# Hybrid decoder layer on eight cores: another order in the prologue and in the final norms, and all sixteen MLP chunks stored in bf16 in the first period

## The diff under test

Only orders, the places of some transfers and the engine of some small steps change; the matmuls are the same. In the prologue the projections zf and zq of group 0 come as a block before the norms of group 1, and the plan's offsets there are given in microseconds, with `STEP` for one projection tile; the attention of group 0 has a set of offsets of its own and 14.0 between tiles. SyncE loads four small constants first, lnmix behind the first tile of x, lnmlp at `sq` of group 0, gfin in period 0, and copies the shifted caches, DRAM to DRAM, in periods 3 and 4. `EARLY` holds all sixteen MLP chunks. The final norm of a group is done in the next period: its sum of squares on VectorE (`n3d`), and one logarithm and one exponential on ScalarE for four tiles (`n3r`). The copies of n2b and the evictions of the first sq tiles pass from VectorE to ScalarE. `x` staging and the norms for the group after next lie some 6 units later in a period, and the scratch for software DMA descriptors is halved. Left out of the diff below are the moved evictions, the split of the decode caches' loads in two, a reordered loop of the decode attention, and small shifts of decode steps.

```diff
-EARLY = (8, 9, 10, 11, 16, 17, 20, 21)
+EARLY = tuple(range(8, 24))
...
 ATT = (("hf", 0.1), ("s0", 1.1), ("e0", 2.3), ("s1", 2.6), ("e1", 4.3), ("hs", 4.6), ("hq", 6.2), ("nz", 6.3),
-       ("hn", 7.2), ("hl", 8.2), ("pt", 8.3), ("ho", 9.7), ("pv", 10.4))
-
-
-def att_items(g, j, base):
-    return [(base + o, (k, g, j)) for k, o in ATT]
-
-
-def gate_items(g, base):
+       ("hn", 8.1), ("hl", 8.2), ("pt", 9.3), ("ho", 10.2), ("pv", 11.6))
+ATT0 = (("hf", 0.0), ("s0", 0.6), ("s1", 1.4), ("e0", 3.0), ("hs", 4.9), ("e1", 5.3), ("hq", 7.2), ("nz", 7.3),
+        ("hn", 7.9), ("hl", 8.0), ("pt", 9.3), ("ho", 9.4), ("pv", 12.0))
+STEP = 1.73
...
     pos = at
-    for kind in ("zf", "zq", "zg"):
-        for g in (0, 1):
-            for h in range(4):
-                ev.append((pos, (kind, g, h)))
-                if (kind, g) == ("zf", 0):
-                    ev += [(pos + 0.2, ("n1a", 1, h)), (pos + 0.4, ("n1s", 1, h)), (pos + 0.6, ("n1b", 1, h))]
-                pos += 1
-    ev += gate_items(0, pos - 0.5)
-    for kind, n in (("sq", 4), ("sk", 1), ("zi", 4), ("sv", 4)):
-        for i in range(n):
-            ev.append((pos, (kind, 0, i)))
-            pos += 1
+    for kind, g in (("zf", 0), ("zq", 0), ("zf", 1), ("zq", 1), ("zg", 0), ("zg", 1)):
+        for h in range(4):
+            ev.append((pos, (kind, g, h)))
+            pos += STEP
+        if (kind, g) == ("zq", 0):
+            for j in range(G):
+                ev += [(pos - 0.4 + 0.1 * j, ("n1a", 1, j)), (pos - 0.37 + 0.1 * j, ("n1s", 1, j)),
+                       (pos - 0.34 + 0.1 * j, ("n1b", 1, j))]
+    e = pos
+    ev += gate_items(0, e + 0.5, 3.2, (0.0, 0.7, 2.0, 3.9))
+    for i in range(4):
+        ev.append((pos, ("sq", 0, i)))
+        pos += STEP
+    ev.append((pos, ("sk", 0, 0)))
+    pos += STEP
+    for i in range(4):
+        ev += [(pos, ("zi", 0, i)), (pos + STEP, ("sv", 0, i))]
+        pos += STEP + 0.45
+    b = e + 15.2
     for j in range(G):
-        b = pos - 1.5 + 6.0 * j
-        ev += att_items(0, j, b)
-        o = b + 11.5
-        ev += [(o, ("out", 0, j, 0)), (o + 0.4, ("out", 0, j, 1)), (o + 1.0, ("n2a", 0, j)), (o + 1.6, ("n2s", 0, j)),
-               (o + 2.6, ("n2b", 0, j))]
-    p3 = pos + 0.5
+        t = b + 14.0 * j
+        ev += att_items(0, j, t, ATT0)
+        o = t + 12.8
+        ev += [(o, ("out", 0, j, 0)), (o + STEP, ("out", 0, j, 1)), (o + 4.3, ("n2a", 0, j)), (o + 6.2, ("n2s", 0, j)),
+               (o + 7.4, ("n2b", 0, j))]
+    p3 = b + 2.4
     for kind, n in (("sq", 4), ("sk", 1), ("zi", 4)):
         for i in range(n):
             ev.append((p3, (kind, 1, i)))
-            p3 += 2.3
-    end = pos - 1.5 + 18 + 11.5 + 1.0
+            p3 += 6.6
+    end = b + 42 + 12.8 + 2 * STEP
     for i in range(4):
         ev.append((end + 0.3 * i, ("sv", 1, i)))
-    return ev, end + 2.0
+    return ev, end + 5.0
...
-                if q == 3 and nh == 1:
-                    o = at + 88.2 + 2.0 * j if p + 2 < NG else pos + 1.3
-                    ev += [(o, ("n3a", p, j)), (o + 1.2, ("n3s", p, j))]
+                if last and (q, nh) == (3, 1):
+                    ev += [(pos + 1.3, ("n3a", p, j)), (pos + 2.5, ("n3s", p, j))]
...
+        a0, step = (9.8, 11.1) if p == 0 else (2.4, 13.3)
         for j in range(G):
-            ev += att_items(p + 1, j, at + a0 + step * j)
+            ev += att_items(p + 1, j, at + a0 + step * j, ATT)
     if p == 0:
-        ev += gate_items(1, at + 0.4)
+        ev += gate_items(1, at + 0.4, 2.0, (0.0, 1.1, 2.2, 3.3))
     if p + 2 < NG:
         for j in range(G):
-            o = at + 7.5 + 12.0 * j
-            ev += [(at + 2.2 + j, ("xstage", p + 2, j)), (o, ("n1a", p + 2, j)), (o + 1.4, ("n1s", p + 2, j)),
-                   (o + 1.5, ("n1t", p + 2, j)), (o + (8.0 if p + 2 == NG - 1 and j == 0 else 2.5), ("xload", p + 1, j))]
+            o = at + 13.5 + 11.0 * j
+            ev += [(at + 8.2 + 0.8 * j, ("xstage", p + 2, j)), (o, ("n1a", p + 2, j)), (o + 1.4, ("n1s", p + 2, j)),
+                   (o + 1.5, ("n1t", p + 2, j)), (o + (10.0 if p + 2 == NG - 1 and j == 0 else 2.5), ("xload", p + 1, j))]
...
+                if kind == "zi":
+                    ev.append((pos + 0.5, ("sv", p + 2, i)))
...
+    if not last:
+
+        for j in range(G):
+            ev += [(pos + 0.3 + 0.9 * j, ("n3d", p, j)), (pos + 5.3 + 0.9 * j, ("n3s", p, j))]
+        ev.append((pos + 4.3, ("n3r", p)))
...
-    nc = bass.Bass("TRN2", target_bir_lowering=False, dynamic_dma_scratch_size=4096)
+    nc = bass.Bass("TRN2", target_bir_lowering=False, dynamic_dma_scratch_size=2048)
...
-    n_const = 7
+    n_const = 4
...
+            elif k == "n3r":
+                act.wait_ge(*on(("ssq3", t[1], 3)))
+                act.activation(out=tv3[:, :], in_=ssq3[:, :], func=AF.Ln, scale=1.0 / D, bias=epsc[:, 0:1]).then_inc(s("tv3"), 1)
+                C.at(("tv3", t[1]), "tv3")
+                act.wait_ge(*on(("tv3", t[1])))
+                act.activation(out=rs3[:, :], in_=tv3[:, :], func=AF.Exp, scale=-0.5).then_inc(s("rs3"), 1)
+                C.at(("rs3", t[1]), "rs3")
...
+            if key == ("n1", 0, 0):
+                dve.wait_ge(s("lnmix"), 16)
+            elif key == ("n2", 0, 0):
+                dve.wait_ge(s("lnmlp"), 16)
...
+            elif k == "n3d":
+                g, j = t[1:]
+                xs_ = res_of(g, j)
+                for nh in range(2):
+                    dve.wait_ge(*on(("res", ("dn", g, 3, nh, j))))
+                if g or j:
+                    dve.wait_ge(*on(("ssq3", g, j - 1) if j else ("ssq3", g - 1, 3)))
+                if j == 0 and g:
+                    dve.wait_ge(*on(("rs3", g - 1)))
+                dve.scalar_tensor_tensor(out=junk3[:, :], in0=xs_[:, :], scalar=1.0, in1=xs_[:, :], op0=ALU.mult, op1=ALU.mult,
+                                         accum_out=ssq3[:, j:j + 1]).then_inc(s("ssq3"), 1)
+                C.at(("ssq3", g, j), "ssq3")
...
-                        pool.wait_ge(*on(("stage", 0, 2)))
-                    elif u == 1:
+                        pool.wait_ge(*on(("stage", 0, 1)))
+                    elif u == 2:
                         pool.wait_ge(*on(("stage", 1, 2)))
...
+        for dst, src in ((lbl, lbl_d), (hgn, hgn_d), (sinkb, sinkb_d), (sinkS, sinkS_d)):
+            sp.dma_start(out=dst, in_=src).then_inc(s("cst"), 16)
         for j in range(G):
             sp.dma_start(out=xres[j], in_=x_d[j * 128:(j + 1) * 128, :]).then_inc(s("x%d" % j), 16)
             C.at(("stage", 0, j), "x%d" % j, 16)
             C.at(("x", 0, j), "x%d" % j, 0)
-        for dst, src in ((lnmix, lnmix_d), (lbl, lbl_d), (hgn, hgn_d), (sinkb, sinkb_d), (sinkS, sinkS_d), (lnmlp, lnmlp_d),
-                         (gfin, gfin_d)):
-            sp.dma_start(out=dst, in_=src).then_inc(s("cst"), 16)
-        sp.dma_start(out=ks_d[:, 0:120, :], in_=ck_d[:, 8:128, :]).then_inc(s("kvc"), 16)
-        sp.dma_start(out=vs_d[:, 0:120, :], in_=cv_d[:, 8:128, :]).then_inc(s("kvc"), 16)
+            if j == 0:
+                sp.dma_start(out=lnmix, in_=lnmix_d).then_inc(s("lnmix"), 16)
         holder = {}
         finals = []
         for t in plan:
             k = t[0]
+            if t == ("sq", 0, 0):
+                sp.wait_ge(*full((("zg", 0, 3), "o")))
+                sp.dma_start(out=lnmlp, in_=lnmlp_d).then_inc(s("lnmlp"), 16)
+            elif t == ("up", 0, 3, 0):
+                sp.dma_start(out=gfin, in_=gfin_d).then_inc(s("gfin"), 16)
+            elif t in (("up", 3, 2, 0), ("up", 4, 2, 0)):
+                sp.wait_ge(*full((("up", t[1], 1, 0), "o")))
+                dst, src = (ks_d, ck_d) if t[1] == 3 else (vs_d, cv_d)
+                sp.dma_start(out=dst[:, 0:120, :], in_=src[:, 8:128, :]).then_inc(s("kvc"), 16)
```

More of the change, by code:

```diff
@@ L48, with att_items, gate_items @@
 ATT = (("hf", 0.1), ("s0", 1.1), ("e0", 2.3), ("s1", 2.6), ("e1", 4.3), ("hs", 4.6), ("hq", 6.2), ("nz", 6.3),
-       ("hn", 7.2), ("hl", 8.2), ("pt", 8.3), ("ho", 9.7), ("pv", 10.4))
-def att_items(g, j, base):
-    return [(base + o, (k, g, j)) for k, o in ATT]
-def gate_items(g, base):
+       ("hn", 8.1), ("hl", 8.2), ("pt", 9.3), ("ho", 10.2), ("pv", 11.6))
+ATT0 = (("hf", 0.0), ("s0", 0.6), ("s1", 1.4), ("e0", 3.0), ("hs", 4.9), ("e1", 5.3), ("hq", 7.2), ("nz", 7.3),
+        ("hn", 7.9), ("hl", 8.0), ("pt", 9.3), ("ho", 9.4), ("pv", 12.0))
+STEP = 1.73
+def att_items(g, j, base, offsets):
+    return [(base + o, (k, g, j)) for k, o in offsets]
+def gate_items(g, base, step, offsets):
     out = []
     for h in range(4):
-        b = base + 2.0 * h
-        out += [(b, ("ga", g, h)), (b + 1.1, ("gs", g, h)), (b + 2.2, ("ge", g, h)), (b + 3.3, ("gm", g, h))]
+        b = base + step * h
+        out += [(b + o, (k, g, h)) for k, o in zip(("ga", "gs", "ge", "gm"), offsets)]
     return out
@@ L103, in period @@
     pos = at
+    last = p == NG - 1
     for q in range(4):
@@ L107, in period @@
             pos += 1
```

(100 more changed lines are left out.)

1 line of the change is left out of this document (added).

## The program it belongs to

```python
xn = _rmsnorm(h, ln_mix)
zq, zf, zi, zg, sq, sk, sv = _split(xn @ w_in)      # 4 x 512 | 512, 128, 128 columns
o_hg, S_new = _hgrn2(zq, zf, zi, zg, lb, hg_norm, S0)   # gated recurrence, 4 heads of 128, chunks
o_swa = _swa_prompt(q, k, v, sinks)                 # window 128, 8 query heads on 2 kv heads of 64
h = h + jnp.concatenate([o_hg, o_swa], axis=-1) @ w_out
u = _rmsnorm(h, ln_mlp) @ w_up                      # 1024 -> 4096
h = h + jnp.square(jax.nn.relu(u)) @ w_down         # 4096 -> 1024
y = _rmsnorm(h, ln_final)
```

## The kernel as it stood

| | before |
|---|---|
| time, median of 3 runs (lowest to highest) | 1800.46 us (1798.08 to 1946.19) |
| profiled execution, time | 1786.59 us |
| its span, slowest core (core 1) | 1785.5 us |
| spans of the cores | 1723.7 to 1785.5 us |
| mean granted clock of TensorE, cores | 0.941 to 0.960 |
| PE busy, core 1 | 1558.3 us (87%) |
| DVE busy | 803.4 us (45%) |
| ACT busy | 843.8 us (47%) |
| POOL busy | 111.1 us (6%) |
| HBM read and written | 266.74 MB, 48.63 MB |

### Its profile

The page is one execution under the profiler, slowest core; times in us unless marked ns, Lnnn a source line. Parts: engine busy times, 40 slices in busy tenths (PEclk is TensorE's granted clock), DMA queues, the critical chain, the costliest instruction groups (busy, mean ns, idle before and its releaser), DMA issues.

```text
span 1785.5 us, 28368 instructions; the slowest of 8 cores (1723.7 to 1785.5 us)
## 1 busy us (share of the span) xinstructions
PE 1558.3 (87%) x8427; PEld 730.1 (41%) x8427; DVE 803.4 (45%) x1597; ACT 843.8 (47%) x1956; POOL 111.1 (6%) x162
## 2 busy tenths in 40 slices
PE   0397679479999999899999989999989979899997
PEld 0143234134444444344444444444434544444544
DVE  1116445243555435443655355544544267555223
ACT  2444344243654445553746365545655365345324
POOL 2000000010010000000000000000000003110000
PEclk9699689699999999999999999999999999899999
DMA  8743279998588856445645555464744477357331
GB/s 223 162 116 96 68 135 130 115 173 219 183 206 185 246 195 242 133 158 165 231 148 177 154 203 187 138 167 158 248 139 142 136 206 244 119 148 223 119 119 60
DMA packets 131762, 295.36 MB, mean 165 GB/s; under 512 B 67584, under 2 KB 93184, under 8 KB 105728
## 3 DMA queue, kind: packets, MB, share of 16 engines
q1 hardware_dynamic: 121984, 259.47, 48.5%
q0 software_dynamic: 9632, 34.08, 12.7%
HBM read 266.74 MB, written 48.63 MB: 177 GB/s over the span
## 4 chain that ended last, share of the span: by engine, by line
PE 67%; ACT 10%; DMA 8%; issue 6%; DVE 5%; SPq 3%; ACTq 0%; DVEq 0%; POOL 0%; POOLq 0%
PE pb L558 32%; PE pb L694 21%; PE pb L565 6%; DMA wbf<-s_wr 4%; DMA s_wr<-wbf 2%; ACT s_junk L819 2%; SPq L1588 2%; ACT s_rl L952 1%; ACT s_Pr L910 1%; PE pb L574 1%; DMA s_gfin<-gfin 1%; PE pb L675 1%; DVE s_xnb L1063 1%; PE pb L627 1%; PE pb L661 1%
## 5 line engine op out<-in xcount | busy, mean ns | idle before, releaser
L558 PE MATMUL pb<-s_hnT,s_wr 128*128 128x512 bf16 x2048 | 494.6, 396 | 33.3 <-DMA s_wr<-wall 18.5
L694 PE MATMUL pb<-s_wr,s_aT 128*128 128x512 bf16 x2048 | 475.4, 384 | 11.3 <-DVE s_xres L1071 4.6
L1071 DVE TENSOR_TENSOR s_xres<-pb,s_xres 128x512 f32<-128x512 f32 x320 | 220.0, 690 | 383.1 <-PE pb L694 271.8
L558 PEld LDWEIGHTS pb<-s_hnT,s_wr 128*128 128x128 bf16 x2048 | 199.6, 101 | 282.7 <-issue 83.2
L694 PEld LDWEIGHTS pb<-s_wr,s_aT 128*128 128x128 bf16 x2048 | 196.6, 99 | 255.6 <-issue 45.2
L952 ACT ACTIVATE s_rl<-pb 128x512 bf16<-128x512 f32 x256 | 152.8, 597 | 252.7 <-PE pb L558 251.1
L558 PE MATMUL pb<-s_XN,s_wr 128*128 128x512 bf16 x952 | 212.9, 385 | 1.0 <-DVE s_XN L1107 1.0
L958 ACT ACTIVATE s_aT<-s_rl 128x512 bf16<-128x512 bf16 x256 | 161.6, 631 | 25.8 <-ACT s_rl L952 0.8
L819 ACT ACTIVATE s_junk<-s_xres 128x1024 bf16<-128x1024 f32 x97 | 102.4, 1055 | 85.4 <-DVE s_xres L1071 84.0
L558 PEld LDWEIGHTS pb<-s_XN,s_wr 128*128 128x128 bf16 x952 | 94.1, 99 | 115.1 <-issue 7.3
L910 ACT ACTIVATE s_Pr<-pb,s_mneg 128x128 bf16<-128x128 f32 x256 | 90.4, 365 | 68.0 <-DVE s_mneg L1194 68.0
(11 more groups left out here) (206 smaller groups left out, 1450.7 us busy)
## 6 DMA issues: line engine op xcount, KB each, us to landing
s_wr<-wbf SPq DMA_DIRECT2D x148, 1024.0 KB, 5.9
s_wr<-wall POOLq DMA_DIRECT2D x31, 1024.0 KB, 16.2
s_xres<-x SPq DMA_DIRECT2D x60, 512.0 KB, 7.3
wbf<-s_wr SPq DMA_DIRECT2D x23, 1024.0 KB, 10.2
y<-s_xres SPq DMA_DIRECT2D x32, 512.0 KB, 3.6
s_SGR<-st SPq DMA_DIRECT2D x16, 256.0 KB, 4.4
ss<-s_SGR SPq DMA_DIRECT2D x16, 256.0 KB, 2.8
s_wr<-wbf SPq DMA_DIRECT2D x6, 512.0 KB, 4.7
```

Of the source, the lines that this page charges most:

```text
L558: m = pe.matmul(PB[b][:, :], lhsT=W[:, k, col:col + 128], rhs=rhs[:, k, :], start=(k == 0), stop=(k == 7))
L694: m = pe.matmul(PB[b][:, :], lhsT=aT[:, f, j * 128:(j + 1) * 128], rhs=W[:, f, :], start=(f == 0), stop=(f == 7))
L1071: dve.tensor_tensor(out=h, in0=PB[b][:, :], in1=h, op=ALU.add).then_inc(s("free%d" % b), 1)
```

## On the chip

New time over old: 0.9481, so faster.

The kernel as changed takes 1705.6 us (median of 4 runs), beside 1799.27 us for the kernel before; the ratio is 0.9481, with a 95% interval of 0.945 to 0.9513. The ratio of each experiment is to the kernel before as it ran beside that experiment.

The account below looks back on a forecast made before the run. TensorE, mostly idle in the first 90 us behind the gfin load and interleaved norms, was taken as the engine the end depends on, with DMA filling period 0: 1800 - 57 + 12, about 1755 us, range 1705 to 1790.

Parts of the forecast that it names:

- should cost and give nothing, with both engines half idle: Final norms, moved to VectorE: forecast to cost and give nothing; no term in the sum.
- 57 us of gains: Prologue and first MLP period: sum of gains from earlier projections (17), zf/zq block (25) and group 0 attention (15).
- dropping the load of gfin: Front of the prologue: without gfin, lnmlp and cache copies there, projections should start about 17 us earlier.
- the block of projections: Prologue, 45 to 90 us: zf and zq of group 0 together should regain about 25 of 27.75 us idle.
- 66.6 us of waits: Prologue: TensorE's waits at transposes of normed rows, put down to zf of group 0 interleaved with group 1 norms.
- the attention of group 0, from which 15 us were hoped for: Prologue, 179 to 223 us and neighbours: steps of 14 instead of 6 put dense work behind waits, 15 us back.
- I charge 12 us: Period 0: net charge for storing eight more 1 MB chunks, whose DMA time was put at 27 us.
- 3.3 us per MB: Period 0 stores: 1 MB takes 3.3 us of all DMA engines, 27 us for eight chunks.
- The forecast's own case for the other side: Period 0: DMA stalls every core like core 1; 27 us plus another 37 us, giving 1807 us; slower 0.07.
- That repays little: Period 1: eight stores and casts leave it, but TensorE hardly waits there, so little is gained; no separate size.

## Afterwards

### Why the prediction was wrong, and what was right in it

The forecast was 1755 us, 45 us less than before; the kernel took 1705.6 us, 94 us less. The sign was right, the gain about twice as large. The sign was right by luck: the forecast reasoned about the prologue and the first two periods alone, and with all of these together the mean core starts period 2 only 1.6 us earlier. The gain lies where the forecast put nothing.

**The main cause.** The periods in the steady part of the kernel (period p holds the MLP of one group of tiles, the attention of the next and the projections of the one after) went from about 191 us to 178 us, because TensorE hardly waits for ScalarE and VectorE there any more (1.7 us in period 3 of the slowest core, beside 9.3 us before). As means of the eight cores, periods 2 to 4 took 191.9, 189.8 and 192.0 us before and 177.9, 177.7 and 178.1 after, and period 5 206.2 and 193.0. From the start of period 2 to the end that makes 57.4 us of the 59.0 us by which the mean core got shorter. Two places in each period lost the time. At its end, value projections of 0.61 us each came one behind another into PSUM banks that ScalarE and VectorE had not yet emptied, while ScalarE also did the final norm (1.05 us for one sum of squares, between two evictions of 0.59 us). That made 4.6 us of waits, and the granted clock fell to 0.50, the level of 1.2 GHz, so that the next 16 matmuls took 6.45 us instead of 3.8. In the attention, two waits of 2.00 and 1.67 us stood ahead of steps that the new offsets put later.

With both the final norms and the value projections put back into the changed kernel a middle period took 184.4 to 184.7 us, with the four waits at its end back; with either one alone 178.7 to 179.4; with only the attention offsets put back 181.4 to 181.6. Against 177.9 that is 6.7 us for the period's end and 3.6 for the attention. With the spread value projections and the new offsets as the only edits of the kernel before, a middle period took 179.2 to 179.5 us, so these two edits alone give 11.9 of the 13.3 us and leave some 1.4 for all else. The 10.3 us that come out by undoing in the changed kernel are fewer; why the two ways differ is left open. That kernel with two edits took 1732.3 us: a ratio of 0.9696, which is 0.0304 of the whole change's 0.0519, or 59% of its gain by the slowest core, and 44.4 of 59.0 us by the mean core.

The Trainium skill, page "TensorE: Matmul & The Clock Gate", section "A second HAM failure mode: psum-queue depth-cycling", tells of a matmul kernel whose small idle times between groups, as it cycles through PSUM banks, make the clock go to and fro between its two levels. By that page the trace agrees: waits of 0.56 to 1.54 us for three PSUM banks, and then 0.50.

**The step that failed: the steady periods were put at nothing.** The forecast's sum has no term for them. The one sentence that bears on them says that the final norms, moved to VectorE and to the next period, "should cost and give nothing, with both engines half idle". The share of busy time was taken for the whole run (45% and 47%), where at the end of a period ScalarE was busy 4.63 of 5 us and TensorE 1.82. In the changed kernel with the value projections at their old place, the norms' move took a middle period from 184.6 to 179.2 us, 5.4 us; with the projections spread it is worth 0.9 us, as either edit relieves the same place. Undoing both costs 32 us in the profiled execution (1735.21 against 1703.32) and 26 us on the mean core: 30 us in periods 1 to 5 and 5 in period 0, less 9 us in period 6, which gets shorter by it. The forecast passed over the interleaved value projections and the shifted attention offsets of the periods altogether, without a reason. The row that would have told it was in the trace before: at 900 to 1100 us TensorE was busy 190.53 of 200 us at a clock of 0.98, so there was idle time, and the busy time itself held slow matmuls.

**The prologue: 57 us of gains.** The mechanism was right for the first 90 us, the size was not. On the mean core the first norm was applied 15.8 us earlier (29.9 to 14.1 us), near the 17 us forecast for dropping the load of gfin. From 45 to 90 us TensorE was busy 15.7 us more (18.1 to 33.8), where 25 us were forecast for the block of projections; of the 66.6 us of waits that were put down to norms standing between projections, 33.7 was the first wait of all, the one for gfin and the first norm. From 90 us to the first MLP tile TensorE was idle 43.4 us instead of 35.8, so the attention of group 0, from which 15 us were hoped for, gave nothing. In all the first MLP tile comes at 218.9 us instead of 241.9, 23.0 us earlier.

**Period 0: "I charge 12 us".** It became 41.9 us longer on average (203.8 to 245.7), so the prologue's gain was gone by its end. With only the old eight chunks stored in period 0, all else as changed, it took 211.0 us. The price was taken as DMA time, 3.3 us per MB; the path seen in the trace is another one: GpSimd stood 36.18 us before a casting load whose slot was still being stored, with the recurrent state's update next in its order, and TensorE waited 18.27 us for that. The forecast's own case for the other side, that period 0 would stall on every core as it did on core 1, came true: it takes 234 to 265 us on the eight cores, beside 238 on core 1 before. The time did not rise to the 1807 us put beside it, since period 1 and the steady periods got shorter. **"That repays little"**, said of the stores and casts that leave period 1, failed as well: with the old stores period 1 took 219.7 us, with the new ones 177.7. Period 2 starts at 649.5 us with the old stores and at 642.3 with the new, a difference that other variants of the changed kernel with the same stores show among themselves (635.1 to 654.5), so the stores are a matter of about nothing. The prologue and periods 0 and 1 as a whole give 1.6 us on the mean core, 644.0 to 642.3.

A casting load must come from GpSimd, by the Trainium skill, page "DMA: Bandwidth & Descriptors", section "SWDGE vs HWDGE vs iDMA"; the trace agrees, as the 31 whole casting loads of the kernel before are issued there, and every copy without a cast on SyncE.

**The slowest core.** The forecast subtracted from the slowest core's time as if it moved like the mean. Before, its period 0 took 238 us, that of core 3 230 and that of the six others 194, so the cores reached period 2 between 623 and 678 us. After, they all have a long period 0 and reach it between 632 and 661. That is 17 us of the 83 us by which the slowest core's span fell, and in the kernel before with two edits alone, where the spread stayed (616 to 676), it was not gained. Other executions agree: from the shortest to the longest core of one execution it is 50 to 75 us in the kernel before, 63 to 75 with the two edits alone, and 23 to 43 in the changed kernel, with 29 to 54 in its variants. With the old eight stores put back it is 36 and 39, so the added stores are not what draws the cores together; which other part does is open. Why cores of one chip differ so in period 0 is not shown by these runs. What goes with it: on the two slow cores GpSimd stood 80.6 and 79.3 us of period 0 for stores to land, on the others 12.0 to 41.3, and DMA transposes and loads of x took 40 to 51 us (medians) to land on core 1, and 6.6 and 9.8 us on core 0.

### What to carry to other kernels

A repeated stretch that is 95% busy is worth a look before any prologue: divide the trace into periods, find the few microseconds in each that idle, and count the slow matmuls behind them too, since 4.6 us of waits cost about 7 here (2.65 us of slow matmuls more). In this kernel short matmul groups did better between long ones, where evictions kept up with the banks; and when two edits relieve the same place, undoing either shows next to nothing (about 1 us here), only undoing both shows what they are worth (6.7 us). Before a gain at the start is counted, ask what the next stretch is limited by: 23 us of it vanished in one that waits for slots and DMA. And look at the mean of the cores beside the slowest one, as a change can move the two by different amounts (59 and 83 us here).

### What the runs showed of the hardware that was not expected

- Four idle times of at most 1.54 us each, with three tiles of 0.61 us between them, were followed by a granted clock of 0.50. In the attention, single waits of 2.00 and 1.67 us at 915 and 923 us left it at 1.00.
- With the stores of sixteen chunks in one period, a store of 1 MB took a median of 19.2 us to land on the slowest core, a load of 512 KB of x 36.4 us, four of the DMA transposes 35.7 us and the four others 7.2, beside 7.6 us for the x loads over the whole run.
- Waits for DMA reached TensorE in period 0 more by way of GpSimd's order of work than directly: on the slowest core 36.9 us for the recurrence, against 17.9 us for a weight chunk itself, and on the mean of the eight cores 26.8 against 10.6 us.
